# Passes of four and two token tiles instead of three and three in the expert stage of a hybrid transformer layer

## The diff under test

Pass 0 takes tiles 0 to 3 and pass 1 tiles 4 and 5. The units are ordered to suit: each head's looked-up tiles and pass-0 tiles first, for all eight heads, then the pass-1 tiles. Of the 256 lookups 144 instead of 152 fall into the first phase and 64 instead of 24 into pass 0. A group of two looked-up rows now has its GELU and its sum one slot after its product, where the GELU came two slots after and the sum two slots after the next group's product; the sum is issued ahead of the next product. The first group stands at slot 12 of the first phase instead of 18. Head 0's gates are added too, instead of written. In the passes ScalarE's exponentials of the choices come behind the block's conversions, and the loads of scores one slot later. Each tile of a pass has its own PSUM buffer, counted from 0 in both passes.

```diff
--- before.py
+++ after.py
@@ -1651,8 +1651,8 @@
 
 
 DENSE = NT - 2
-PASSES = ((0, 1, 2), (3, 4, 5))
-EARLY_SLOTS, PASS_SLOTS = 152, 24
+PASSES = ((0, 1, 2, 3), (4, 5))
+EARLY_SLOTS, PASS_SLOTS = 144, 64
 RING_IN, RING_OUT = 8, 6
 TD = DENSE * P
 HD = TD // 2
@@ -1669,9 +1669,8 @@
 def unit_order():
 
 
-    looked_up = tuple(range(DENSE, NT))
-    return ([(head, tile) for head in range(PH) for tile in (looked_up if head < 5 else ()) + PASSES[0]]
-            + [(head, tile) for head in range(PH) for tile in (looked_up if head >= 5 else ()) + PASSES[1]])
+    return ([(head, tile) for head in range(PH) for tile in tuple(range(DENSE, NT)) + PASSES[0]]
+            + [(head, tile) for head in range(PH) for tile in PASSES[1]])
 
 
 def unit_pieces():
@@ -1795,14 +1794,14 @@
         def group_slot(g):
 
             if g < EARLY_SLOTS // GROUP:
-                return WT + 18 + (g * 7) // 5
+                return WT + 12 + (g * 23) // 15
             g -= EARLY_SLOTS // GROUP
-            return OUT + 8 + 9 * g if g < PASS_SLOTS // GROUP else OUT + NK + 3 + 3 * (g - PASS_SLOTS // GROUP)
+            return OUT + 8 + (g * 16) // 5 if g < PASS_SLOTS // GROUP else OUT + NK + 2 + 5 * (g - PASS_SLOTS // GROUP)
 
         groups = SLOTS // GROUP
         groups_at = {group_slot(g): g for g in range(groups)}
-        gelu_at = {group_slot(g) + 2: g for g in range(groups)}
-        sums_at = {group_slot(g) + 3 if g >= EARLY_SLOTS // GROUP - 1 else group_slot(g + 1) + 2: g for g in range(groups)}
+        gelu_at = {group_slot(g) + 1: g for g in range(groups)}
+        sums_at = {group_slot(g) + 1: g for g in range(groups)}
         assert len(groups_at) == len(gelu_at) == len(sums_at) == groups
         row_end = max(sums_at) + 1
 
@@ -1820,7 +1819,7 @@
             if i < 7:
                 return 0
             if i < 31:
-                return EARLY_SLOTS * ((i - 7) * TOPK + k + 1) // (24 * TOPK)
+                return min(EARLY_SLOTS, EARLY_SLOTS * ((i - 7) * TOPK + k + 1) // (23 * TOPK))
             return EARLY_SLOTS + (PASS_SLOTS * ((i - 32) * TOPK + k + 1) // ((len(dense) - 32) * TOPK) if i > 31 else 0)
 
         @block.sync
@@ -1890,8 +1889,7 @@
                 if c == NK - 3:
                     load_out(0)
             load_out(1)
-            for slot in (OUT, OUT + 1):
-                next_scores(slot)
+            next_scores(OUT)
             for p, tiles in enumerate(PASSES):
                 sp.wait_ge(h_stored, 16)
                 sp.dma_start(rest[p][:, :, 0:len(tiles) * P],
@@ -1901,7 +1899,7 @@
             sp.dma_start(gain[:, :], fin_row.broadcast_to([P, D])).then_inc(gain_ready, 16)
             for q in range(2, 2 * NK):
                 load_out(q)
-                next_scores(OUT + q)
+                next_scores(OUT + q - 1)
                 if q == NK + 8:
                     for i, tile in enumerate(PASSES[0]):
                         sp.wait_ge(scaled_out, i + 1)
@@ -1956,8 +1954,7 @@
                     pool.wait_ge(added[tile % 4], scatters(head - 1, tile))
                 for k in range(TOPK):
                     pool.indirect_dma_start(gates_flat, bass.IndirectOffsetOnAxis(ap=idx[:, n, k:k + 1], axis=0),
-                                            gates[:, n, k:k + 1], None, compute_op=ALU.add if head else ALU.bypass
-                                            ).then_inc(added[tile % 4], 16)
+                                            gates[:, n, k:k + 1], None, compute_op=ALU.add).then_inc(added[tile % 4], 16)
                     for p in range(turn, rows_by(i, k)):
                         look_up(p)
                     turn = max(turn, rows_by(i, k))
@@ -2059,15 +2056,14 @@
 
             def block_out(p, r, first_block=False, last_block=False):
                 for i, tile in enumerate(PASSES[p]):
-                    n = p * len(PASSES[0]) + i
-                    if first_block and n < 4:
-                        pe.wait_ge(gelu_done, NK + n + 1)
-                    if first_block and n >= 4:
-                        pe.wait_ge(half_out, n - 3)
-                        pe.wait_ge(other_out, n - 3)
+                    if first_block and p == 0:
+                        pe.wait_ge(gelu_done, NK + i + 1)
+                    if first_block and p == 1:
+                        pe.wait_ge(half_out, i + 1)
+                        pe.wait_ge(other_out, i + 1)
                     for x, w in ((ah[r], vh[r]), (al[r], vh[r]), (ah[r], vl[r])):
                         for a in range(2):
-                            last = nc.tensor.matmul(ps[n % 4][:, a, :], x[:, i * P:(i + 1) * P],
+                            last = nc.tensor.matmul(ps[i][:, a, :], x[:, i * P:(i + 1) * P],
                                                     w[:, a * HALF:(a + 1) * HALF],
                                                     start=(first_block and x is ah[r] and w is vh[r]),
                                                     stop=False, skip_group_check=True)
@@ -2075,7 +2071,7 @@
                         if i == 0:
                             pe.wait_ge(rest_ready[p], 16)
                         for f in range(KC):
-                            last = nc.tensor.matmul(ps[n % 4][:, f // 4, (f % 4) * P:(f % 4 + 1) * P],
+                            last = nc.tensor.matmul(ps[i][:, f // 4, (f % 4) * P:(f % 4 + 1) * P],
                                                     rest[p][:, f, i * P:i * P + P], consts["ident"][:, :],
                                                     start=False, stop=(f % 4 == 3), skip_group_check=True)
                         last.then_inc(sums_full, 1)
@@ -2169,7 +2165,7 @@
                     act.wait_ge(sums_full, first + i + 1)
                     if p:
                         act.wait_ge(out_stored, 16 * len(PASSES[0]))
-                    nc.scalar.activation(done[i][:, 0:HALF], ps[(first + i) % 4][:, 0, :], ACT.Copy).then_inc(half_out, 1)
+                    nc.scalar.activation(done[i][:, 0:HALF], ps[i][:, 0, :], ACT.Copy).then_inc(half_out, 1)
 
             def squares(p):
                 first = p * len(PASSES[0])
@@ -2230,10 +2226,10 @@
             gates_exp(OUT)
             for q in range(1, 2 * NK):
                 row_gelu(OUT + q)
-                gates_exp(OUT + q)
                 if q == NK + RING - 1:
                     halves(0)
                 highs_out(q)
+                gates_exp(OUT + q)
                 if q == NK + 6:
                     squares(0)
                 if OUT + q == row_end:
@@ -2387,7 +2383,7 @@
                     dve.wait_ge(sums_full, p * len(PASSES[0]) + i + 1)
                     if p:
                         dve.wait_ge(out_stored, 16 * len(PASSES[0]))
-                    nc.vector.tensor_copy(done[i][:, HALF:D], ps[(p * len(PASSES[0]) + i) % 4][:, 1, :]).then_inc(other_out, 1)
+                    nc.vector.tensor_copy(done[i][:, HALF:D], ps[i][:, 1, :]).then_inc(other_out, 1)
 
             def normalize(p):
                 first = p * len(PASSES[0])
@@ -2444,8 +2440,8 @@
                     low_in(WT + c + 1)
                 for n, piece in pieces_of(WT + c):
                     choose(n, piece)
+                row_sums(WT + c)
                 row_hidden(WT + c)
-                row_sums(WT + c)
                 if ahead(WT + c) is not None:
                     multiply(ahead(WT + c))
                     lows_out(ahead(WT + c))
@@ -2458,8 +2454,8 @@
                 lows_out(q_out)
                 for n, piece in pieces_of(OUT + q_out):
                     choose(n, piece)
+                row_sums(OUT + q_out)
                 row_hidden(OUT + q_out)
-                row_sums(OUT + q_out)
                 if q_out == NK + 6:
                     normalize(0)
                 if OUT + q_out == row_end + 1:
```

## What the kernel has to compute

```python
q = (hn @ w_query).reshape(B, S, 8, 2, 128)
s = einsum('bshpd,hpkd->bshpk', q, sub_keys)          # 2 x 128 scores for each token and head
v1, i1 = top_k(s[..., 0, :], 16);  v2, i2 = top_k(s[..., 1, :], 16)
cand = v1[..., :, None] + v2[..., None, :]            # 256 pairs
cv, ci = top_k(cand, 16)
expert = i1[ci // 16] * 128 + i2[ci % 16]
gate = softmax(cv)
pre = einsum('tkd,td->tk', expert_u[expert], x)       # 128 experts for each token
out = einsum('tk,tkd->td', gelu(pre) * gate, expert_v[expert])
```

## Baseline

| | |
|---|---|
| median of 3 runs | 4376.98 us (4367.3 to 4385.95) |
| profiled execution | 4351.74 us |
| its span in the trace | 4350.1 us |
| TensorE busy, matmuls | 3796.7 us, 87% |
| VectorE busy | 2797.0 us, 64% |
| GpSimd busy | 1936.8 us, 45% |
| ScalarE busy | 1248.5 us, 29% |
| 768 gate scatters on GpSimd | 1275.0 us busy, 1.66 us each |
| DMA, mean over the span | 181 GB/s |

### One profiled run, no edit

How to read it: one execution, slowest core, us unless ns; L and a number is a source line. 1 busy time by engine, 2 the same in 40 slices (tenths; PEclk the granted TensorE clock), 3 DMA queues, 4 the chain that set the end, 5 groups by cost and what they waited for, 6 DMA issues and landing times.

```text
span 4350.1 us, 54965 instructions
## 1 busy us (share of the span) xinstructions
PE 3796.7 (87%) x19168; PEld 3236.6 (74%) x19168; DVE 2797.0 (64%) x5235; ACT 1248.5 (29%) x1836; POOL 1936.8 (45%) x1384
## 2 busy tenths in 40 slices
PE   6958688888788888999988888998778988999998
PEld 5834378777666666889988888998756876878777
DVE  5453366767413335855877777887788655589897
ACT  2013323233202122133322222232223322333333
POOL 2013132332200001765778787768888887012120
PEclk9979889899889999999999999999899998999999
DMA  2239300000121013446778788888778988799997
GB/s 98 96 145 399 137 13 13 8 17 8 63 73 63 5 39 116 94 87 191 239 237 239 237 242 243 257 277 245 214 198 228 270 232 255 223 356 385 370 382 255
DMA packets 365582, 788.59 MB, mean 181 GB/s; under 512 B 126352, under 2 KB 234896, under 8 KB 331536
## 3 DMA queue, kind: packets, MB, share of 16 engines
q1 hardware_dynamic: 210320, 451.28, 30.5%
q0 software_dynamic: 155136, 336.01, 26.0%
HBM read 643.09 MB, written 144.05 MB: 181 GB/s over the span
## 4 chain that ended last, share of the span: by engine, by line
POOL 20%; PE 19%; DMA 8%; issue 7%; DVE 6%; DVEq 2%; ACT 1%; SPq 0%; POOLq 0%; ACTq 0%
POOL gates_d L1958 17%; PE peer_ps L2070 9%; PE peer_ps L1978 5%; PE peer_ps L1992 4%; DMA late_in<-gates_d 3%; DMA rows<-in_expert_uv,peer_idx 2%; DVE peer_acc L2363 2%; DMA peer_rows<-in_expert_uv,peer_idx 2%; POOL peer_rows L1938 1%; POOL rows L1938 1%; DVEq L2362 1%; PE peer_ps L2016 1%; POOL late_rows L1938 1%; DVEq L2278 1%; DVE rows L2348 1%
## 5 line engine op out<-in xcount | busy, mean ns | idle before, releaser
L1958 POOL DMA_INDIRECT gates_d<-peer_gates,peer_idx x768 | 1275.0, 1660 | 337.8 <-issue 227.7
L1978 PE MATMUL peer_ps<-high,peer_uh 128*128 128x384 f32 x2048 | 540.1, 345 | 123.7 <-DVE peer_ul L2265 112.7
L1978 PE MATMUL peer_ps<-low,peer_uh 128*128 128x384 f32 x2048 | 533.5, 342 | 0.0
L1978 PE MATMUL peer_ps<-high,peer_ul 128*128 128x384 f32 x2048 | 532.1, 341 | 0.0
L1978 PEld LDWEIGHTS peer_ps<-high,peer_uh 128*128 128x128 f32 x2048 | 378.6, 194 | 139.0 <-issue 121.7
L2070 PE MATMUL peer_ps<-peer_vh,peer_ah 128*128 128x512 f32 x1026 | 329.5, 403 | 79.9 <-DVE peer_al L2382 79.9
L2116 ACT ACTIVATE peer_uh<-peer_raw 128x1024 fp32r<-128x1024 f32 x144 | 152.4, 1058 | 819.9 <-PE peer_ps L1978 793.8
L1978 PEld LDWEIGHTS peer_ps<-low,peer_uh 128*128 128x128 f32 x2048 | 381.7, 194 | 0.0
L1978 PEld LDWEIGHTS peer_ps<-high,peer_ul 128*128 128x128 f32 x2048 | 381.5, 193 | 0.0
L1938 POOL DMA_INDIRECT late_rows<-in_expert_uv,peer_idx x104 | 135.4, 1302 | 500.5 <-DVE peer_acc L2363 471.8
L2070 PE MATMUL peer_ps<-peer_vh,peer_al 128*128 128x512 f32 x1026 | 324.7, 398 | 0.0
(11 more groups left out here) (437 smaller groups left out, 7832.1 us busy)
## 6 DMA issues: line engine op xcount, KB each, us to landing
late_in<-in_expert_uv SPq DMA_DIRECT2D x170, 512.0 KB
gates_d<-mla_zeros POOLq DMA_DIRECT2D x128, 512.0 KB, 29.5
peer_raw<-in_expert_u SPq DMA_DIRECT2D x128, 512.0 KB
hidden_d<-peer_hid SPq DMA_DIRECT2D x128, 384.0 KB, 3.0
peer_val<-in_expert_uv SPq DMA_DIRECT2D x86, 512.0 KB, 5.3
late_in<-hidden_d SPq DMA_DIRECT2D x170, 192.0 KB
late_in<-gates_d SPq DMA_DIRECT2D x170, 192.0 KB
peer_act_in<-hidden_d SPq DMA_DIRECT2D x86, 192.0 KB, 5.7
```

Source lines behind the costliest of these rows:

```text
L1958: pool.indirect_dma_start(gates_flat, bass.IndirectOffsetOnAxis(ap=idx[:, n, k:k + 1], axis=0), gates[:, n, k:k + 1], None, compute_op=ALU ...
L1978: last = nc.tensor.matmul(ps[i][:, a, 0:HD], w[:, cols], x[:, kc, a * HD:(a + 1) * HD], start=(kc == 0 and w is uh[i % 2] and x is high), ...
```

## Expected

GpSimd was taken to bound the expert stage up to the last gate, and transfers pass 1. Pass 0 begins 65 us sooner and the passes shorten by about 18 us in sum: about 80 us gained, 4297 us, range 4215 to 4370.

## On the chip

Run time went up by 1.1%.

The changed kernel takes 4415.92 us (4407.49 to 4429.43, 10 runs) against 4367.83 us of the kernel before, measured beside it: ratio 1.0112, 95% interval 1.0086 to 1.0139. It is slower by 1.1%. Its profiled execution has a span of 4401.0 us, 51 us more than before.

What follows compares the result with a forecast made beforehand.

Steps and rivals of the forecast that it cites:

- GpSimd bounds the first phase and starts sooner: First phase: GpSimd sets the pace; starting early regains about 75 us of its waits, and pass 0 begins 65 us sooner.
- The lengths of the two passes before: Kernel before: the first pass was taken to last 568 us and the second 645 us.
- The four-tile pass takes 735 us: Pass 0: 24 matmuls a block instead of 18, 788 or 740 us at two earlier rates; taken as 735, after 568.
- The two-tile pass takes 460 us: Pass 1: 151 MB instead of 201 at 330 to 370 GB/s, 410 to 470 us; taken as 460, down from 645.
- Freeing rows a block after their product: Lookups: rows freed a slot after their product instead of about three, part of the about 75 us of GpSimd's waits regained.
- The strongest rival: Pass 0: GpSimd, VectorE, TensorE and DMA engines, each over 85% full, block each other; 830 us, time 4395; chance of slower 0.11.

## Looking back

### Why the prediction was wrong

It forecast 4297 us and a gain of 80; the kernel lost 48 (4367.83 to 4415.92). The main cause is the uneven split. It moved a third of the second pass's matmuls into the first pass, and that pass grew from 645 to 796 us. The relieved pass gave back only 10 us, 559 after 569, because its time was then set by the cycle of its three load buffers and no longer by TensorE. Three runs show it. With passes of three and three and the rest of the change the kernel took 4306.5 us, 1.25% less than before; with a third of the two-tile pass's matmuls left out that pass still took 561 us; with a fourth load buffer in that pass, and nothing else, it took 459 us and the kernel 4311.7.

- **GpSimd bounds the first phase and starts sooner: right.** The prediction counted 75 us regained and let the four-tile pass begin 65 us sooner. It began 87 us sooner (3035.6 after 3122.9), 80 of them within the phase, and the last scatter that it needs was issued at 3026.5 us, where the prediction had 3035. GpSimd issued 105 operations in 200 us instead of 101, and the 86 us of waits for rows were gone; of the 105 us of waits for choices 75 stayed, one wait before the first scatter. With passes of three and three but the sooner sums, the phase had 39 of the 80 us.
- **The lengths of the two passes before: misread.** The prediction took 568 and 645 us, with the end of the first pass at about 3690 us, near the last gate (3674 us). By the matmuls of its last block the first pass ended at 3768 us and lasted 645 us, and the second 569; that the two numbers are nearly the same ones in the other order is chance. So the second pass was near what TensorE needs (853 matmuls in 200 us of its middle, TensorE 99% busy), beside full DMA engines, and the first one was the pass with slack. The prediction named only the transfers as the second pass's bound.
- **The four-tile pass takes 735 us: too little by 61.** The prediction's own row of that pass, 780 matmuls in 200 us, gave 788; it went below that with the rate of the other pass and with records that might be missing. None is missing: the trace before has all 4608 matmuls of the two passes. TensorE at its steady rate needs 702 us (875 matmuls in 200 us, 3072 in all). The 94 us above that are two losses, counted in matmuls at that rate: some 70 us before 3400 us, most of it while the first loads land and VectorE still makes the last choices (500 matmuls in the first 164 us), and some 27 between 3400 and 3700 us, where TensorE waits for rows that GpSimd fetches between its scatters. From the start of the pass to the last gate GpSimd took 676 us, where the prediction had 640. With 58 of the pass's 64 lookups left out the second loss was gone and the pass took 771 us; with a third less matmuls it took 763, so TensorE is not its only bound. That the choices cause the first loss is read from the trace and was not tried.
- **The two-tile pass takes 460 us: the step that failed most, by 99 us.** It divided 151 MB by 330 to 370 GB/s (408 to 458 us; the prediction wrote 410 to 470). The bytes were right, the rate was not: 273 GB/s, because each load had to wait until its buffer was free. The time came out of the cycle of buffers instead: 22.1 us for five blocks, in which the third block's buffer is free only after two products, two blocks and a sum of two rows (9.7 us), its load then takes 9.9 us beside 2 MB of looked-up rows, and the block that waited for it 2.6 us more. With the sum three blocks after its product instead of one the pass took 500 us, without the lookups 473 (a load's median landing was then 4.7 us instead of 8.9), with a fourth buffer 459 at 347 GB/s, which is the forecast figure.
- **Freeing rows a block after their product: right in the first phase, harmful in the two-tile pass.** In the first phase GpSimd had waited for free rows. In the two-tile pass it stood idle for 19 us of each cycle, and the earlier sum only delayed the conversions: putting the old lag back in that pass alone shortened it by 59 us, and the kernel was level with the one before (ratio 0.9988, interval 0.9965 to 1.0011).
- **The strongest rival had half of it.** It saw the four-tile pass at 830 us with the engines blocking each other, and the time at 4395 us; the pass went to 796. It still trusted the second pass to fall to 460, so that its time came near the measured one by errors that partly cancel.

The Trainium skill's page "DMA: Bandwidth & Descriptors", section "Rules for kernel authors", says to issue a transfer early and to wait for it late, after compute, so that its fixed setup cost overlaps. The runs agree: with the fourth buffer, which lets each load be issued a block sooner, the median landing of a load stayed at 8.9 us, and VectorE's waits for loads fell from 104.0 to 37.2 us (3900 to 4270 us, all buffers).

### What to carry to other kernels

Work that is moved between passes is paid for where it arrives; it is given back only if the resource relieved is still the one that sets the pass it left. Before a rate in GB/s is put into a sum, ask whether the buffers keep loads in flight at that rate: with n buffers, n blocks cannot take less than one load plus the engines' work between a buffer's landing and its release, and that work includes whatever else stands in the same engine's order. A pass ends with its last matmul, not with the last instruction of a neighbour that happens to end near it.

### What was not expected of the hardware

- A gate scatter that adds takes GpSimd 1.54 to 2.6 us, with a median of 1.57, and one that writes mostly 0.96 (single instructions from 1745 us on in the changed kernel and from 1752 us on in the kernel before). With 96 of the 768 written and nothing else changed, the scatters' busy time is 1288.7 us instead of 1355.5, and yet this was worth only 20 us of the first phase and nothing behind it.
- In the two-tile pass TensorE idled between blocks, and its granted clock was 0.90 of 2.4 GHz (the mean over 200 us of time at 2.4 and at 1.2 GHz), and 0.78 with a third less matmuls; the pass took 559 and 561 us, so the lower clock did not lengthen it.
